# Layer two of a three-layer transformer block: the forget-gate attention's steps in pairs

## The edit

The steps of a = 1 go in pairs, as layer one's do. A new table `turns_b` puts seven visits behind units 12, 14, 15, 17, 18, 20 and 21, in place of the nine visits behind units 16 to 24. Both steps of a pair now lie in W0 and W1 side by side, the transposes go back into these banks, and the values of steps 0 to 2 and 3 to 5 go to two banks (W3 and W2). VectorE takes the pair's two `att_step`s ahead of the `lo` of the next unit, and the two `att_scale`s ahead of the `lo` one unit later; ScalarE takes the exponentials and copies behind the `hi` of the next unit. `o_hi` and `o_lo` of a = 1 stand at units 20 and 22. The first steps of a = 2 stay behind units 23 and 24, and two of their waits are on other counters. Transfers and their order are as before.

```diff
--- before.py
+++ after.py
@@ -342,7 +342,7 @@
             return (0, 4, 6, 8, 12, 14)[n]
 
         def o_bank(a, half):
-            return W3 - half if a == 0 else W3
+            return W3 - half if a < 2 else W3
 
         Y_SLOT = (0, 0, 1, 1)
         Y_DONE = (0, 6, 8, 10)
@@ -351,12 +351,11 @@
         steps_h = {H_FROM: ((0, 0),), H_FROM + 1: ((1, 0),), H_FROM + 5: ((2, 0), (0, 1)), H_FROM + 6: ((1, 1),),
                    H_FROM + 10: ((2, 1),)}
         turns_a = {25: 0, 28: 1, 29: 2, 32: 3, 33: 4, 35: 5, 36: 6}
-        steps_ab = {(17 + n, 1): [(1, n)] for n in range(-1, 5)}
-        steps_ab.update({(23, 0): [(1, 5), (2, -1)], (23, 1): [(1, 6), (2, 0)], (24, 0): [(1, 7), (2, 1)]})
+        turns_b = {12: 0, 14: 1, 15: 2, 17: 3, 18: 4, 20: 5, 21: 6}
+        steps_ab = {(23, 0): [(2, -1)], (23, 1): [(2, 0)], (24, 0): [(2, 1)]}
         for n, at in enumerate(((25, 1), (26, 0), (26, 1), (27, 0), (27, 1), (28, 0))):
             steps_ab[at] = [(2, n + 2)]
-        steps_ab_v = {at: [s for s in steps_ab[at] if s not in ((1, 5), (2, -1))] for at in steps_ab}
-        steps_ab_v.update({(22, 1): [(1, 5)], (24, 1): [(2, 2)], (25, 1): ()})
+        steps_ab_v = {**steps_ab, (23, 0): (), (24, 1): [(2, 2)], (25, 1): ()}
         steps_cd = {(24 + (n + 1) // 2, (n + 1) % 2): [(3, n)] for n in range(-1, 8)}
         SB_SCORES = {8: 0, 10: 1, 13: 2, 17: 3}
         SB_SUMS = {10: 0, 13: 1, 16: 2, 19: 3}
@@ -660,7 +659,7 @@
                     pe.wait_ge(sem("evac_v"), 4 + n // 3)
                 if N >= 1:
 
-                    pe.wait_ge(sem("att_nmx"), N)
+                    pe.wait_ge(sem("att_ptc" if (a, n) == (2, 0) else "att_nmx"), N)
                 w = P * (t + 1)
                 for i, (p, j, h) in enumerate(hs):
                     c = i // 2 * w
@@ -670,7 +669,10 @@
             def att_turn(a, n):
                 N = STEPS * a + n
                 pe.wait_ge(sem("att_nrm"), N + 1)
-                if n >= 1 or a == 2:
+                if (a, n) == (2, 0):
+
+                    pe.wait_ge(sem("y_lo"), Y_DONE[2])
+                elif n >= 1:
 
                     pe.wait_ge(sem("att_ptc"), N)
                 for c in range(4):
@@ -1070,17 +1072,13 @@
 
             def steps(plan, u, part):
                 for a, n in plan.get((u, part), ()):
-                    if (a, n) == (1, -1):
-
-                        pe.wait_ge(sem("fx_q"), 1)
-                        pe.wait_ge(sem("evac_v"), evac_v_no["fk"])
                     if (a, n) == (3, -1):
 
                         pe.wait_ge(sem("ml_T"), 3)
                         pe.wait_ge(sem("evac"), evac_no["kn"] + 1)
                     if n == 2:
 
-                        pe.wait_ge(sem("evac"), evac_no[{1: "fv", 2: "bv", 3: "vn"}[a]] + 1)
+                        pe.wait_ge(sem("evac"), evac_no[{2: "bv", 3: "vn"}[a]] + 1)
                     att_step(a, n, *operands[a])
 
             seq = [(n, k) for n in ("fa", "fq", "fk", "fv", "bv", "bq", "bk") for k in range(JOBS[n]["n"])]
@@ -1090,6 +1088,15 @@
                 if u >= 3:
                     unit(name, k, h_all, lambda: steps(steps_ab, u, 0))
                 steps(steps_ab, u, 1)
+                if u in turns_b:
+                    if turns_b[u] == 0:
+
+                        pe.wait_ge(sem("fx_q"), 1)
+                        pe.wait_ge(sem("evac_v"), evac_v_no["fk"])
+                    if turns_b[u] == 2:
+
+                        pe.wait_ge(sem("evac"), evac_no["fv"] + 1)
+                    pair_step(1, turns_b[u], *operands[1])
                 if u == 2:
                     spread_rs(1)
                 if u == 7:
@@ -1572,10 +1579,12 @@
                     att_step(a, n)
 
             for u in range(29):
-                if u == 25:
-                    o_hi(1, 1)
+                if u in (20, 22):
+                    o_hi(1, 0 if u == 20 else 1)
                 steps(steps_ab_v, u, 0)
                 hi(base + u + LEAD)
+                if u - 1 in turns_b:
+                    pair_step(1, turns_b[u - 1])
                 steps(steps_ab_v, u, 1)
                 if u == 17:
                     evac("bv", bv, rows=1)
@@ -1818,14 +1827,14 @@
                 t, hs = heads(a, n)
                 N = STEPS * a + n
                 w = P * (t + 1)
-                dve.wait_ge(sem("att_qk"), N + 2 - n % 2 if a == 0 else N + 1)
+                dve.wait_ge(sem("att_qk"), N + 2 - n % 2 if a < 2 else N + 1)
                 if n >= 2 or a == 2:
 
                     dve.wait_ge(sem("att_exp"), N - 1)
                 c = mx_at(n)
                 for i, (p, j, h) in enumerate(hs):
                     at = i // 2 * w
-                    if a == 0:
+                    if a < 2:
                         at += n % 2 * S
                     m = dve.tensor_tensor_reduce(Lb[:, n % 2, i * w:(i + 1) * w], ps[:, W0 + j, at:at + w],
                                                  bias(h, t), 1.0, -3e38, ALU.add, ALU.max, mx[:, c + i:c + i + 1])
@@ -2253,8 +2262,14 @@
                     att_slot(a, n, bias_of[a])
 
             for u in range(29):
-                if u == 25:
-                    o_lo(1, 1)
+                if u in (20, 22):
+                    o_lo(1, 0 if u == 20 else 1)
+                if turns_b.get(u - 1, 1) % 2 == 0:
+                    for n in (turns_b[u - 1], turns_b[u - 1] + 1):
+                        att_step(1, n, bias_of[1])
+                if turns_b.get(u - 2, 6) in (0, 2, 4):
+                    for n in (turns_b[u - 2], turns_b[u - 2] + 1):
+                        att_scale(1, n)
                 steps(steps_ab_v, u, 0)
                 if u < 22:
                     steps(steps_ab_v, u, 1)
```

## What the kernel has to compute

```python
def fox_attention(q, k, v, log_f):
    cum = jnp.transpose(jnp.cumsum(log_f, axis=1), (0, 2, 1))
    ...
        s = jnp.einsum('bqhd,bkhd->bhqk', qb, k).astype(jnp.float32) * scale
        s = s + cq[..., :, None] - cum[..., None, :]
        mask = k_pos[None, :] <= q_pos[:, None]
        p = jax.nn.softmax(jnp.where(mask, s, -jnp.inf), axis=-1)
        return jnp.einsum('bhqk,bkhd->bqhd', p.astype(v.dtype), v)
...
def even_mixer(h, w_in, b_forget, rel_bias, w_out):
    qa, ka, va, fa, qb, kb, vb = _split(h @ w_in, SPLIT_AB)
    ...
    o_a = fox_attention(heads(qa, H_FOX), heads(ka, H_FOX), heads(va, H_FOX), log_f)
    o_b = chunked_relpos_attention(heads(qb, H_CHK), heads(kb, H_CHK), heads(vb, H_CHK), rel_bias)
    return jnp.concatenate([o_a, o_b], axis=-1) @ w_out
```

## The kernel as it stood

| | us |
|---|---|
| median of three runs | 1028.91 (1028.77 to 1029.45) |
| the profiled execution: time | 1029.23 |
| the profiled execution: span, first to last instruction | 1027.4 |
| TensorE busy in that span | 1019.4 |

### Profiler output for the unedited kernel

The page is one execution under the profiler, slowest core; times in us unless marked ns, Lnnn a source line. Parts: engine busy times, 40 slices in busy tenths (PEclk is TensorE's granted clock), DMA queues, the critical chain, the costliest instruction groups (busy, mean ns, idle before and its releaser), DMA issues.

```text
span 1027.4 us, 15936 instructions
## 1 busy us (share of the span) xinstructions
PE 1019.4 (99%) x5620; PEld 867.1 (84%) x5620; DVE 718.0 (70%) x1146; ACT 574.1 (56%) x876; POOL 9.5 (1%) x21
## 2 busy tenths in 40 slices
PE   9999999999999999999999999999999999999997
PEld 7988888888888888888778888888898878888886
DVE  5899768787666655678776855666678868665564
ACT  6756675764544443564766534445669756443442
POOL 0010000000000000000000000000000000000000
PEclk9999999999999999999999999999999999999999
DMA  8855445464555566547324664555455335666441
GB/s 282 279 178 191 144 155 193 150 202 163 184 185 204 199 204 229 185 142 261 131 82 139 231 203 165 183 191 200 148 200 164 124 123 189 202 225 203 164 163 41
DMA packets 53845, 184.94 MB, mean 180 GB/s; under 512 B 6000, under 2 KB 9504, under 8 KB 53792
## 3 DMA queue, kind: packets, MB, share of 16 engines
q1 hardware_dynamic: 52736, 183.17, 53.5%
q10 hardware_dynamic: 1056, 1.06, 0.3%
HBM read 183.14 MB, written 1.07 MB: 179 GB/s over the span
## 4 chain that ended last, share of the span: by engine, by line
PE 98%; DMA 1%; DVE 0%; ACT 0%; SPq 0%; issue 0%; POOL 0%; POOLq 0%; ACTq 0%; DVEq 0%
PE ps L451 17%; PE ps L453 17%; PE ps L452 17%; PE ps L938 15%; PE ps L943 8%; PE ps L495 7%; PE ps L500 4%; PE ps L579 3%; PE ps L914 2%; PE ps L667 1%; PE ps L691 1%; PE ps L556 1%; PE ps L917 1%; DMA raw<-stream 1%; PE ps L563 0%; PE ps L1128 0%
## 5 line engine op out<-in xcount | busy, mean ns | idle before, releaser
L1758 DVE TENSOR_TENSOR wlo<-raw,whi 128x1024 fp32r<-128x1024 f32 x338 | 408.4, 1224 | 204.4 <-ACT whi L1237 203.4
L1237 ACT ACTIVATE whi<-raw 128x1024 fp32r<-128x1024 f32 x338 | 350.4, 1054 | 226.7 <-PE ps L943 138.9
L451 PE MATMUL ps<-whi,y_hi 128*128 128x512 f32 (+1 forms) x518 | 203.7, 393 | 0.2 <-issue 0.2
L452 PE MATMUL ps<-wlo,y_hi 128*128 128x512 f32 (+1 forms) x518 | 201.3, 389 | 0.0
L453 PE MATMUL ps<-whi,y_lo 128*128 128x512 f32 (+1 forms) x518 | 201.2, 388 | 0.0
L938 PE MATMUL ps<-hT,whi 128*128 128x512 f32 x696 | 161.9, 390 | 0.0
L938 PEld LDWEIGHTS ps<-hT,whi 128*128 128x128 f32 x696 | 130.2, 188 | 26.9
L453 PEld LDWEIGHTS ps<-whi,y_lo 128*128 128x128 f32 x518 | 97.3, 188 | 20.3
L451 PEld LDWEIGHTS ps<-whi,y_hi 128*128 128x128 f32 x518 | 97.4, 188 | 19.4 <-issue 0.9
L452 PEld LDWEIGHTS ps<-wlo,y_hi 128*128 128x128 f32 x518 | 97.5, 188 | 18.3
L451 PE MATMUL ps<-whi,hT 128*128 128x512 f32 (+3 forms) x244 | 92.4, 378 | 0.1
(11 more groups left out here) (280 smaller groups left out, 1013.4 us busy)
## 6 DMA issues: line engine op xcount, KB each, us to landing
raw<-stream SPq DMA_DIRECT2D x338, 512.0 KB, 4.1
x<-x_in SPq DMA_DIRECT2D x2, 512.0 KB, 4.0
arena<-scratch ACTq DMA_DIRECT2D x1, 1024.0 KB, 11.8
arena<-rb SPq DMA_DIRECT2D x1, 1024.0 KB, 6.6
bm<-decay SPq DMA_DIRECT2D x1, 1024.0 KB, 6.9
out<-arena SPq DMA_DIRECT2D x2, 320.0 KB, 2.2
cst<-const SPq DMA_DIRECT2D x1, 520.0 KB, 8.1
raw<-stream SPq DMA_DIRECT2D x2, 256.0 KB, 5.2
```

Of the source, the lines that this page charges most:

```text
L451: pe.matmul(o, a[0], b[0], start=start, stop=False)
L452: pe.matmul(o, a[0], b[1], start=False, stop=False)
L1237: act.activation(whi[:, u % RING, :], raw[:, u % RAW, :], ACT.Copy).then_inc(sem("hi_done"), 1)
L1758: dve.tensor_tensor(wlo[:, u % RING, :], raw[:, u % RAW, :], whi[:, u % RING, :].bitcast(F32), ALU.subtract).then_inc(sem("lo_done"), 1)
```

## On the chip

New time over old: 1.0012, so close to no change.

The changed kernel takes 1030.33 us (median of 20 runs, 1029.99 to 1031.34) against 1029.11 (20 runs) for the kernel before: a ratio of 1.0012, 95% interval 1.0006 to 1.0017. That is slower by 1.2 us, inside the 0.2% that the prediction takes as "the same", in the stated range, and 0.4 above the forecast of +0.8. (Against the forecast time of 1029.7 it is 0.6; the other 0.2 lie in the kernel before, which had a median of 1028.91 when the prediction was made.) The profiled execution has a span of 1028.2 us.

The account below looks back on a forecast made before the run. The prediction took TensorE, busy 99% of the span, to bound the kernel. Its terms, -1.5 + 1.9 + 0.4 = +0.8 us on 1028.91, gave a median of 1029.7 us, range 1028.0 to 1031.4.

Parts of the forecast that it names:

- TensorE's pieces: TensorE's visits to attention in the stage from fv to woa: merged a = 1 pieces gain 1.5 us.
- The first wait: First pair's transposes, behind unit 14: TensorE waits for VectorE's scaling, queued behind a bias tile; loss 1.9 us.
- The second wait: Logits of a = 2, step 0, in unit 23: wait for bk's scaled first half, no longer covered; loss 0.4 us.
- The later turns: Second and third pairs' transposes: no wait at the second, 0 taken at the third with 0.7 us as bound.
- Rival A: Whole stage: TensorE waits for nothing and the merged pieces are clear gain, 1027.4 us; chance 0.10.
- rival B: Third pair's transposes: they wait too, about 1 us, up to 0.7 + 1.14, giving 1030.7 to 1031.4; chance 0.12.
- rival C: TensorE's merged pieces: merging saves nothing and both waits stay, 1031.2 us; chance 0.06.
- Rival D: After TensorE's wait: granted clock falls from 2.4 to 1.2 GHz, total over 1031.0 us; chance 0.06.

Follow-up runs that it names:

- the last version: Changed kernel with unit 13's bias tile and copy behind the first scaling, last values split into eight in unit 23 and eight behind it: 1027.81 us, ratio 0.9987.
- the unmerged version: Changed kernel with the first and second pairs' values in visits of their own behind units 16 and 19: 1031.05 us in its one run.

## Afterwards

### Why the prediction was right, and where its sum was off

**TensorE's pieces: -1.5, measured -1.5.** Without its three losses (2.0, 0.37 and 0.2) the changed kernel's stage would take 56.84, that is 1.46 less than 58.30; the last version, with 0.2 left at the transposes, comes to the same.

**The first wait: 1.9, measured 2.0.** TensorE arrived at 481.5 (481.27 and the 0.23 of a matmul) and began the next unit at 484.28, instead of 0.79 after it arrived. The place, the cause and the queue behind it were as stated; the experiments that took 1.56 out of the queue and put 0.65 in moved the stage by 1.58 and 0.65. What was sized low is the second group of transposes: half of 0.87 was put there, and with the visit split it takes 0.66 in the chain. A little of that came back, since the last matmul before the transposes ended 2.16 us before the scaling did (481.66 and 483.82), where the sum had 2.29.

**The second wait: 0.4, measured 0.37** (unit 23's logits start 2.30 after the unit, 514.23 to 516.53, instead of the 1.93 from unit 23 to what follows its first eight matmuls in the kernel before, 511.29 to 513.22). Eight or sixteen values ahead of it remove it.

**What was missing: a third wait, 0.2, and a fourth behind the stage, 0.3.** The prediction let a = 2 keep what it had. It looked at the logits of a = 2, step 0, and not at those of step 1 behind unit 23. They need step 0's maxima, which VectorE had at 518.44; TensorE was ready some 0.2 earlier (1.32 from the eight matmuls of 256 columns to these logits, 1.14 where values follow them in the last version). Before, values and transposes of a = 1 stood ahead of them too, the same cover that was noticed for the first logits. This and the 0.1 above make +0.8 into the stage's +1.11. Nor did it look at the logits of step 3, where the kernel before had nothing to spare: there bk's second half was scaled 2.76 us after woa's first matmul, now it is 3.08 after it. In the trace ScalarE takes the copy of that half later, behind exponentials that waited for VectorE's maxima; no run tests this. With these 0.3 the change costs some +1.4, and the median's +1.2 has an interval of 0.6 to 1.7. The two profiled spans differ by 0.8, since the trace of before had lost 0.55 at its start.

**The later turns: right.** Both visits take 0.87 and have no wait. The third pair's scaling ended at 506.56, just after its first transposes had begun (506.53) and before the second four needed it. The 0.7 that the range kept for this pair was not used, and without it the bound would have been +1.4; that the result lay well inside the range is partly luck, since this room was meant for another wait than those that came. Rival A fails by the first wait, rival B by the third turn, rival C is refuted by the unmerged version. Rival D, at 0.06, was nearer than it looked: it came when one copy made the idle stretch 2.94 us.

### What to carry to other kernels

When steps are merged so that one engine has fewer and longer visits, the gain is on that engine and is read from its own pieces; the price is that the pieces between which others did their work are gone. For each wait that is left, list what stands ahead of its producer in the producer's own queue, and move behind the producer whatever is needed only later: here four bias instructions and a copy, worth 1.75 us (57.27 against 59.02), more than the 1.11 us that the change cost this stage. And go through every consumer that the removed pieces had covered, not only the first.

### What the runs showed of the hardware

An idle stretch of TensorE of 2.94 us cost 1.55 us on top of itself, since the granted clock stood at 1.2 GHz afterwards; stretches of 1.57 and 2.23 us in profiled executions left it at 2.4 GHz. The Trainium skill ("TensorE: Matmul & The Clock Gate", section "Why this matters for your kernels") advises against long idle gaps between bursts of matmuls for this reason; the trace agrees as to the fall.
